# Expert chunks behind the loop: the next chunk's gate and up products put ahead of the turning of the current one's gated rows

### Which function is being tuned?

```python
h = silu(einsum('nd,edf->nef', t, w_gate)) * einsum('nd,edf->nef', t, w_up)
y = einsum('nef,efd->nd', h * comb[:, :, None], w_down)   # 32 experts, D 1024, FF 256
x = layer_norm(ALPHA * x + gate2 * y, ln2_g, ln2_b)
```

### What does the change do?

In iterations from 20 on (but for the last) the gate and up products of chunk i + 1 move from the end of the iteration to its head, in front of the turning of chunk i's gated rows. ScalarE's silu of chunk i + 1 moves likewise in front of the copying of chunk i's down product. Chunks before the loop, and the loop itself, stay as they are.

```diff
@@ TensorE, main_chunks
                     for i in range(first, end):
                         b = i % 2
+                        if SPLIT <= i < end - 1:
+                            main_gate_up(i + 1)
                         wait(h_ready, l, i + 1)
                         wait(hT_ready, l, i - 1)
                         tr(ps[:, 2 + 5 * b, 0:P], hrow[:, b, :], ident).then_inc(h_turned.sem, 1)
@@
                             down(b, s, down_done)
-                        if i + 1 < end:
+                        if i + 1 < min(end, SPLIT):
                             main_gate_up(i + 1)
@@ ScalarE, main_chunks
                     main_silu(first)
                     for i in range(first, end):
+                        if SPLIT <= i < end - 1:
+                            main_silu(i + 1)
                         wait(down_done, l, i + 1)
@@
-                        if i + 1 < end:
+                        if i + 1 < min(end, SPLIT):
                             main_silu(i + 1)
```

### What did one profiled run look like?

How to read it: one execution, slowest core, us unless ns; L and a number is a source line. 1 busy time by engine, 2 the same in 40 slices (tenths; PEclk the granted TensorE clock), 3 DMA queues, 4 the chain that set the end, 5 groups by cost and what they waited for, 6 DMA issues and landing times.

```text
span 1089.8 us, 14815 instructions
## 1 busy us (share of the span) xinstructions
PE 927.5 (85%) x5692; PEld 551.3 (51%) x5692; DVE 371.2 (34%) x915; ACT 237.4 (22%) x568; POOL 178.4 (16%) x214
## 2 busy tenths in 40 slices
PE   5999899974999876888889998998488887778886
PEld 3655465533555534454545645553355554445444
DVE  0178452255111111112527846224611111111135
ACT  2110365042111110121220026603311111012113
POOL 5000000003222222221020000000322222222200
PEclk9999999996999999999999998999699999989998
DMA  9992261295999999997995216309699999899951
GB/s 305 373 386 115 95 251 61 87 371 203 383 413 415 413 413 413 412 392 311 380 369 215 116 46 236 125 21 376 247 354 412 414 414 413 345 415 410 414 223 58
DMA packets 80900, 321.93 MB, mean 295 GB/s; under 512 B 13359, under 2 KB 25991, under 8 KB 57537
## 3 DMA queue, kind: packets, MB, share of 16 engines
q1 hardware_dynamic: 66016, 295.72, 68.7%
q0 software_dynamic: 14816, 25.29, 6.4%
HBM read 321.46 MB, written 23.59 MB: 317 GB/s over the span
## 4 chain that ended last, share of the span: by engine, by line
PE 67%; DMA 13%; DVE 7%; SPq 6%; ACT 5%; issue 2%; POOLq 0%; ACTq 0%; DVEq 0%; POOL 0%
PE ps L1169 15%; PE ps L910 11%; DMA ring<-in_w_up 8%; PE ps L1184 8%; PE ps L1122 8%; PE ps L913 4%; PE ps L885 3%; PE ps L841 2%; DMA arena<-u_rows,row_idx 2%; PE ps L1177 2%; SPq L611 2%; SPq L604 2%; DMA ring<-in_w_mod 2%; ACT arena L1435 1%; DMA y_pairs<-tail,row_idx 1%
## 5 line engine op out<-in xcount | busy, mean ns | idle before, releaser
L1169 PE MATMUL ps<-ring,tail 128*64 128x256 f32 x1760 | 205.1, 384 | 10.2 <-DMA ring<-in_w_up 8.4
L1169 PEld LDWEIGHTS ps<-ring,tail 128*64 128x64 f32 x1760 | 144.2, 139 | 83.1 <-issue 25.2
L1908 DVE TENSOR_TENSOR arena<-arena,ps 128x128 f32<-128x128 f32 x68 | 19.5, 287 | 365.3 <-ACT arena L1470 365.3
L910 PE MATMUL ps<-uT,ring 128*128 128x384 f32 x352 | 118.2, 493 | 2.0 <-ACT uT L1319 2.0
L1184 PE MATMUL ps<-ring,krow 128*64 128x512 f32 x408 | 104.8, 633 | 3.0 <-issue 2.2
L738 POOL DMA_INDIRECT y_pairs<-tail,row_idx x58 | 57.7, 994 | 289.5 <-ACT tail L1495 283.6
L910 PEld LDWEIGHTS ps<-uT,ring 128*128 128x128 f32 x352 | 67.4, 192 | 46.2 <-issue 3.4
L1495 ACT ACTIVATE tail<-ps 128x512 f32<-128x512 f32 x58 | 34.6, 597 | 190.3 <-PE ps L1184 190.3
L733 POOL DMA_INDIRECT arena<-u_rows,row_idx x66 | 68.9, 1043 | 36.3 <-issue 20.1
L1625 DVE SCALAR_TENSOR_TENSOR arena<-arena,dw 128x414 f32<-128x414 f32 x118 | 67.6, 644 | 0.0
L1470 ACT ACTIVATE arena<-ps 128x128 f32<-128x128 f32 x68 | 18.9, 278 | 214.0 <-PE ps L1169 197.2
(11 more groups left out here) (281 smaller groups left out, 1059.8 us busy)
## 6 DMA issues: line engine op xcount, KB each, us to landing
ring<-in_w_gate SPq DMA_DIRECT2D x55, 1024.0 KB, 17.9
ring<-in_w_up SPq DMA_DIRECT2D x55, 1024.0 KB, 23.8
ring<-in_w_down SPq DMA_DIRECT2D x55, 1024.0 KB, 23.5
ring<-in_w_mod SPq DMA_DIRECT2D x10, 3072.0 KB, 10.8
arena<-in_w_gate SPq DMA_DIRECT2D x13, 1024.0 KB, 16.1
arena<-in_w_up SPq DMA_DIRECT2D x13, 1024.0 KB, 19.8
arena<-in_w_down SPq DMA_DIRECT2D x13, 1024.0 KB, 19.3
ring<-in_w_in SPq DMA_DIRECT2D x8, 1536.0 KB, 17.1
```

The lines of the kernel that those rows point to most:

```text
L910: last = mm(ps[:, n % 4, 0:T], slot[s][:, k, c:c + P], uT[:, k, :], start=(k == 0), stop=(k == KD - 1))
L1169: last = mm(ps[W * half:W * (half + 1), b, 0:2 * P].rearrange("p (j f) -> p j f", j=2), xc[:, b, k, :], gate_up_w[s][:, :, k, half * P:(ha ...
```

### What were the times without the change?

| what | value |
|---|---|
| time, median of 3 | 1090.11 us |
| time of the profiled execution | 1091.42 us |
| its span in the profile | 1089.8 us |
| TensorE matmul busy | 927.5 us (85%) |
| TensorE weight load busy (beside the matmuls) | 551.3 us (51%) |
| VectorE busy | 371.2 us (34%) |
| ScalarE busy | 237.4 us (22%) |
| GpSimd busy | 178.4 us (16%) |
| read from HBM, rate over the span | 321.46 MB, 317 GB/s with what is written |
| chain that ended last | PE 67%, DMA 13%, DVE 7%, SPq 6%, ACT 5% |
| largest transfer in that chain | `ring<-in_w_up`, 8% |

### What did the forecast say?

The prediction took full weight transfers (411 GB/s) as the bound, so filled gaps gain nearly nothing; delays of 4.1 and 2.5 us, with a lengthened other path, made about 7 us, from 1090.1 to 1097 us, range 1091 to 1101.

### What happened to the run time?

The kernel now needs 0.57% more time.

The changed kernel took 1097.75 us (median of 7 runs, 1096.05 to 1103.85) against 1091.53 us (7 runs of the kernel before, 1090.07 to 1093.93; the first three of them gave the 1090.11 us above): 1.0057 times the time before, 95% interval 1.0039 to 1.0075. That is 6.2 us more. The profiled executions took 1096.05 us, and 1091.42 us before.

What follows compares the result with a forecast made beforehand.

Steps and rivals of the forecast that it cites:

- The filled gaps would count for nothing: Behind the loop, ten TensorE gaps in each of two layers, 14 us in all, become waits for weights; nearly none counts.
- The other side: Behind the loop, earlier products free slots, loads follow and 14 us come through: 1076 us; faster by over 0.5%, chance 0.08.
- A down product would come late: At the second layer's end, chunk 28's down product ends at 1042.1 at the earliest instead of 1035.6, 6.5 us later.
- the two down products that stand back to back behind the last gate and up products: At each layer's end, the last two down products lengthen the other path to the products needing the sums; no separate size.
- late sums: VectorE's last sums come 6.5 us later, so the products needing them lose 4.1 us in the second layer, 2.5 in the first.

### Why was the prediction right?

**The time.** Forecast were 1097 us with a range of 1091 to 1101, and slower as the likeliest; measured were 1097.75 us, 1.0057 times the time before (interval 1.0039 to 1.0075), 6.2 us more. The time was right; half of the reason was right, and the price was put on the wrong path.

**The filled gaps would count for nothing: right, and shown.** The prediction said that the 20 gaps of 0.70 us, in which TensorE waits for the gated rows, would turn into waits for weights, since the transfers run full at 411 GB/s and the last weights land when they did. In the changed kernel those waits are gone (15.2 us, and 5.3 us for gathered rows), and waits for up weights rose from 3.0 to 31.9 us, at 413 GB/s in the middle of the stage. From the start of chunk 20's products to those of chunk 30, which begin as its weights land, it took 75.16 us before and 75.13 after in the first layer, 77.97 and 79.25 in the second. When the loads of the last eleven chunks were halved, the same change made the kernel 18.1 us faster instead of 6.2 slower (1061.35 against 1079.41 us). So the order does save TensorE's time, and it is the transfers that keep it from counting. The other side that the prediction named, with 14 us coming through by earlier loads, did not happen, and its premise held only in part: a slot is also freed by a down product, and these came later, so that chunk 30's up weights were asked for 7.3 us later in the second layer, and still landed 16.5 us after their issue instead of 22.8.

**A down product would come late: right.** TensorE works its instructions off in order, and chunk 28's down product now stands behind products that wait for chunk 29's weights. It ended at 1035.6 us before and was foreseen at 1042.1 at the earliest; it started at 1041.77 and lasted 1.94 us, to 1043.7.

**Which path makes it cost: wrong.** The prediction carried the sum along the results of chunk 28: stored, read back and summed by VectorE, the sums ending at 1063.9 and the products that need them waiting 4.1 us in one layer and 2.5 in the other. The sums ended at 1062.5 and 522.2 us, 5.1 and 2.1 us later than before and not 6.5, and the products that read them began at 1064.38 and 526.01, without a wait. When chunk 30's products alone were moved, so that chunk 28's down product stood where it had stood, the kernel still took 1102.1 us against 1092.86. What sets the end is TensorE's own work behind the last weights: the chain that ended last runs there through the gate and up products of chunk 30, the last two down products and ScalarE's copies of them, and not through the sums. The prediction named this path in one sentence (the two down products that stand back to back behind the last gate and up products) and gave it no price of its own; it measured 3.3 us a layer.

**The main cause.** From the start of chunk 29's products, which begin when their weights land, to the products behind the last chunk it took 18.40 us in each layer before and 21.7 us after, 6.6 us in both layers beside 6.2 us between the medians. In the 7.8 us until chunk 30's weights are there TensorE used to make chunk 29's down product; now it makes chunk 28's and waits 1.50 us, and the down product of chunk 29, 3.62 us, is left for the time behind the last gate and up products, where TensorE has no wait for weights left that it could fill. The same stretch follows the time in the runs that moved only some chunks: with the last four in the old order 18.4 us and 1.0002 times the time, with only the last in the old order 20.3 us and 1.0034 times, with the last alone in the new order 23.0 and 23.6 us and 1.0083 times. Of the last two stretches, 1.69 us each are products at a lower clock.

**So the size was right by luck, by two prices that happened to agree:** 6.6 us foreseen for late sums, which nobody waited for, and 6.6 us measured for work moved behind the last weights, which the rest of the layer did wait for.

### What carries over to other kernels?

In a stage that is paced by its transfers, count the work that is left once the last bytes have landed, not the gaps in between: here a filled gap only became a wait (23.5 us of idle time turned into 31.9), and a product of 3.62 us deferred past the last landing cost 3.3 us a layer. Running ahead on an in-order engine paid here only where its inputs were already there (18.1 us gained with half the weights, 6.2 lost with all), so try it with the transfers made lighter before trusting or dropping it. If one order is better in the middle and another at the end, keep the end's own order for the last few chunks: here four chunks in the old order were enough to lose nothing (1.0002 times the time), though nothing was won either. And ask what else the moved work releases: the delayed down products also free the slots of later loads.

### What did the hardware show that was not expected?

By the medians, moving one chunk cost more than moving ten, and the trace puts the excess on the clock: with chunk 30 alone moved, TensorE waited 3.73 and 4.37 us for the weights and then needed 5.36 us for 32 products that take 3.67 elsewhere, at a mean granted clock of 0.68 over them, a mixture of the two levels of 1.2 and 2.4 GHz. Behind a wait of 1.50 us the same products took 3.67 us at 1.00. The Trainium skill (TensorE: Matmul & The Clock Gate, Why this matters for your kernels) warns that idle gaps between matmul bursts send the clock back to its lower level. The trace agrees, but the length of one wait does not settle it: in the changed kernel the products behind a wait of 1.93 us took 5.36 us as well, at a mean granted clock of 0.68, while those behind a wait of 2.24 us took 3.67 at 1.00. Its lines, one from each layer:

```profile
458.81 5.36 PE L1169 MATMUL ps<-arena,tail 128*64 128x256 f32 x32 [1.93 <-DMA arena<-in_w_up]
...
1013.12 3.67 PE L1169 MATMUL ps<-ring,tail 128*64 128x256 f32 x32 [2.24 <-DMA ring<-in_w_up]
```
